# Attention probabilities turned by VectorE in 32x32 blocks and put in order through DRAM, in place of TensorE turns

## What was changed

Piece C goes. When the probabilities of a head are ready, VectorE turns them in blocks of 32x32 (each block in place within its own partitions) and writes the result to `s_sb[:, 1, :]`. SyncE moves that through DRAM: one store of 640 KB, a wait for it, and four loads, which bring the blocks to the partitions where they belong, into `s_sb[:, 0, :]`. ScalarE then puts the columns in order with one copy to `att_t`, in unit 16 + 3h behind the two tanh of that unit. Product D stands in the same unit as before. The scores of the next head no longer wait for the turned copy, but for VectorE's reading of the last scores.

```diff
-    ATT.setdefault(ATT0 + 3 * _h + 2, []).append(("C", _h))
...
-AO = [0, 512, 896, 1152]
-AT_AT = [(4, 0), (5, 0), (6, 0), (6, 256)]
+IN_ORDER_AT = {ATT0 + 3 * _h + 3: _h for _h in range(HEADS)}
+TURN_AT = {ATT0 + 3 * _h + 6: _h for _h in range(HEADS)}
...
-        att_t = s_sb[:, 1, :]
+        moved = s_sb[:, 0, :].rearrange("p (a t j) -> p t a j", a=4, j=32)
+        att_t = s_sb[:, 1, :].rearrange("p (t q) -> p t q", q=P)
...
+            def turn(h):
+                n = line.part * HEADS + h
+                sp.wait_ge(vector_done, line.at(f"turned{h}"))
+                sp.dma_start(att_dram[n % 2], s_sb[:, 1, :]).then_inc(att_out, 16)
+                sp.wait_ge(att_out, 16 * (n + 1))
+                for b in range(4):
+                    sp.dma_start(s_sb[32 * b:32 * b + 32, 0, :].rearrange("i (a f) -> i a f", a=4),
+                                 att_dram[n % 2].rearrange("(a i) f -> i a f", a=4)[:, :, 320 * b:320 * b + 320]
+                                 ).then_inc(att_in, 16)
+
             for g in range(2, TOTAL):
+                line.begin(g // NU)
+                if g % NU in TURN_AT:
+                    turn(TURN_AT[g % NU])
...
+                            if k in IN_ORDER_AT:
+                                h = IN_ORDER_AT[k]
+                                act.wait_ge(att_in, 64 * (l * HEADS + h + 1))
+                                op(att_t.rearrange("p t (a j) -> p t a j", a=4), moved, labels=(f"att{h}",))
...
-                        elif job == "C":
-                            for (bank, c0), o, w in (((4, 0), 0, 512), ((5, 0), 512, 384), ((6, 0), 896, 384)):
-                                op(att_t[:, o:o + w], ps[:, bank, c0:c0 + w], labels=(f"att{h}",), needs=(f"C{h}",))
...
-                    free = (f"C{h - 1}", f"D{h - 1}") if h else ()
+                    free = (f"D{h - 1}",) if h else ()
...
                     op(lambda: dve.scalar_tensor_tensor(s0, s1, rc[:, 4 + qb:5 + qb], s0, ALU.mult, ALU.add),
-                       f"probs{h}", independent=min(qb, 1))
+                       independent=min(qb, 1))
+
+                op(lambda: dve.transpose(s_sb[:, 1, :].rearrange("p (b t i) -> p t b i", b=4, i=32),
+                                         s_sb[:, 0, :].rearrange("p (t b i) -> p t b i", b=4, i=32)), f"turned{h}")
...
-                        pe.wait_ge(scalar_done, line.at(f"att{h - 1}"))
+                        pe.wait_ge(vector_done, line.at(f"sc_freeB_{h - 1}"))
...
-                elif job == "C":
-                    pe.wait_ge(vector_done, line.at(f"probs{h}"))
-                    for kb in range(TB):
-                        bank, c0 = AT_AT[kb]
-                        for qb in range(kb, TB):
-                            c = c0 + P * (qb - kb)
-                            s0 = SO[qb] + P * kb
-                            i = pe.transpose(ps[:, bank, c:c + P], s_sb[:, 0, s0:s0 + P], ident[:])
-                    line.done(i, f"C{h}")
                 elif job == "D":
...
-                            c = AO[kb] + P * (qb - kb)
-                            i = pe.matmul(misc[:, P * qb:P * qb + P], att_t[:, c:c + P], v_sb[:, kb, P * h:P * h + P],
+                            i = pe.matmul(misc[:, P * qb:P * qb + P], att_t[:, SO[qb] // P + kb], v_sb[:, kb, P * h:P * h + P],
```

More of the change, by code:

```diff
@@ L433, in build @@
         wsbs_dram = nc.dram_tensor("wsbs_dram", (DEPTH, 2, P, S), F32).ap()
+        att_dram = nc.dram_tensor("att_dram", (2, P, 1280), F32).ap()
         resid_dram = nc.dram_tensor("resid_dram", (P, KD, S), F32).ap()
@@ L449, in build @@
             sem("wsbs_in"), sem("resid_out"), sem("resid_in"), sem("mem_in"))
+        att_in, att_out = sem("att_in"), sem("att_out")
         bias_in = [sem("bias_in0"), sem("bias_in1")]
@@ L1857, in _ @@
                     if k == 26:
-                        pe.wait_ge(scalar_done, line.at("att3"))
+                        pe.wait_ge(vector_done, line.at("sc_freeB_3"))
                         column_sums("mem", (), mem_sums, MB)
```

## The program it belongs to

```python
logits = jnp.einsum('bqhmd,bkhmd->bhmqk', q_blk, k) * scale + bias[None, :, None]
logits = jnp.where(visible, logits, NEG_INF)
p = jax.nn.softmax(logits, axis=-1)
attn = p[:, :, 0] - lam * p[:, :, 1]
return jnp.einsum('bhqk,bkhe->bqhe', attn.astype(v.dtype), v)
```

## Where the time went without the edit

| | before |
|---|---|
| median of 3 runs | 1756.15 us (1756.13 to 1756.55) |
| span of the profiled execution (its own time is not listed apart from the runs) | 1754.5 us |
| TensorE busy | 1746.8 us, 100% of the span |
| VectorE busy | 1269.8 us, 72% |
| ScalarE busy | 744.8 us, 42% |
| mean busy share of the DMA queue of the loads | 27.4% |
| chain that ended last, by engine | TensorE 96%, VectorE 2%, ScalarE 1% |
| ten turns and their 80 matmuls (L1751) | 10.0 us busy |
| a weight load of 1,024 KB, issue to landing (median) | 4.8 us |

### Profiler output for the unedited kernel

One profiled execution on the slowest core, in us unless ns is written; L12 is line 12 of the kernel. 1 busy time (PEld: TensorE's weight loads), 2 busy tenths in 40 slices (PEclk: granted clock), 3 DMA queues, 4 the chain that ended last, 5 costly groups with the idle time before them and its releaser, 6 DMA issues.

```text
span 1754.5 us, 21902 instructions
## 1 busy us (share of the span) xinstructions
PE 1746.8 (100%) x8231; PEld 1454.1 (83%) x8231; DVE 1269.8 (72%) x1688; ACT 744.8 (42%) x967; POOL 487.5 (28%) x204
## 2 busy tenths in 40 slices
PE   9999999999999999999999999999999999999998
PEld 7888888888888888888888888888888888888888
DVE  7998767573678777577779787665746797585585
ACT  4234654343564443343432345543445544343343
POOL 4453000103034244444133620010030333444440
PEclk9999999999999999999999999999999999999999
DMA  6532222322322332232231312223222223322321
GB/s 216 192 120 73 103 103 96 127 90 97 119 82 87 122 116 79 98 115 85 107 144 72 145 69 106 103 97 120 97 97 96 97 99 118 121 72 97 120 75 70
DMA packets 30698, 185.97 MB, mean 106 GB/s; under 512 B 3709, under 2 KB 6013, under 8 KB 10241
## 3 DMA queue, kind: packets, MB, share of 16 engines
q1 hardware_dynamic: 28380, 172.71, 27.4%
q0 software_dynamic: 1648, 11.54, 1.7%
q10 hardware_dynamic: 564, 0.33, 0.1%
HBM read 179.25 MB, written 7.68 MB: 107 GB/s over the span
## 4 chain that ended last, share of the span: by engine, by line
PE 96%; DVE 2%; issue 1%; ACT 1%; POOL 0%; DVEq 0%; POOLq 0%; ACTq 0%
PE ps L1640 28%; PE ps L1656 28%; PE ps L1641 28%; PE ps L1582 2%; PE ps L1576 2%; PE ps L1575 2%; PE ps L1739 1%; PE ps L1759 1%; DVE merged L1202 1%; DVE x_tl L985 1%; PE ps L1751 0%; PE ps L1670 0%; PE ps L1891 0%; PE ps L1884 0%; PE ps L1885 0%
## 5 line engine op out<-in xcount | busy, mean ns | idle before, releaser
L1640 PE MATMUL ps<-x_hd,w_hd 128*128 128x512 f32 x1568 | 612.8, 391 | 0.2
L1641 PE MATMUL ps<-x_tl,w_hd 128*128 128x512 f32 x1568 | 610.4, 389 | 0.0
L566 POOL TENSOR_TENSOR w_tl<-raw,w_hd 128x2048 fp32r<-128x2048 f32 x79 | 366.1, 4634 | 534.4 <-ACT w_hd L684 400.7
L684 ACT ACTIVATE w_hd<-raw 128x2048 fp32r<-128x2048 f32 (+2 forms) x159 | 298.2, 1876 | 324.8 <-PE ps L1641 240.3
L1656 PE MATMUL ps<-x_hd,w_tl 128*128 128x512 f32 x1568 | 373.4, 389 | 0.0
L1640 PEld LDWEIGHTS ps<-x_hd,w_hd 128*128 128x128 f32 x1568 | 294.4, 188 | 62.5 <-issue 0.8
L1656 PEld LDWEIGHTS ps<-x_hd,w_tl 128*128 128x128 f32 x1568 | 294.1, 188 | 61.0
L1641 PEld LDWEIGHTS ps<-x_tl,w_hd 128*128 128x128 f32 x1568 | 294.4, 188 | 60.3
L1640 PE MATMUL ps<-ring_hd,w_hd 128*128 128x512 f32 (+1 forms) x640 | 241.1, 381 | 0.0
L1641 PE MATMUL ps<-ring_tl,w_hd 128*128 128x512 f32 (+1 forms) x640 | 239.8, 379 | 0.0
L1347 DVE SCALAR_TENSOR_TENSOR merged<-merged 128x512 f32<-128x512 f32 x44 | 183.3, 4166 | 20.7 <-ACT merged L684 20.3
(11 more groups left out here) (227 smaller groups left out, 1646.1 us busy)
## 6 DMA issues: line engine op xcount, KB each, us to landing
raw<-units SPq DMA_DIRECT2D x154, 1024.0 KB, 4.8
bias_t<-bias_tiles POOLq DMA_DIRECT2D x8, 256.0 KB, 5.5
cg<-mem_t POOLq DMA_DIRECT2D x2, 1024.0 KB, 6.8
resid<-x_t POOLq DMA_DIRECT2D x1, 2048.0 KB, 8.2
resid_dram<-resid POOLq DMA_DIRECT2D x1, 2048.0 KB, 9.1
resid<-resid_dram POOLq DMA_DIRECT2D x1, 2048.0 KB, 8.8
out<-resid SPq DMA_DIRECT2D x7, 256.0 KB, 2.7
resid<-x_t SPq DMA_DIRECT2D x3, 512.0 KB, 9.0
```

Source lines behind the costliest of these rows:

```text
L566: line.done(pool.tensor_tensor(w_tl[:, k % 2, :], raw[:, k % 2, :], w_hd[:, k % 2, :].bitcast(F32), ALU.subtract), of_unit("tail", g))
L684: line.done(act.activation(out, in_, func, **kw), *labels)
L1640: pe.matmul(dst, w_hd[:, slot, w], hd[:, src, :], start=kc == 0, stop=False)
L1641: i = pe.matmul(dst, w_hd[:, slot, w], tl[:, src, :], start=False, stop=False)
```

## A guess before measuring

TensorE was taken to bound the kernel where the change acts. The sum was 1756.15 + 9.7 (first heads' delay) - 6.5 (turns removed in six other heads) + 1.5 (late transfers), about 1761 us, range 1753 to 1771.

## On the chip

The edit hardly moved the run time (+0.4%).

| | before | after |
|---|---|---|
| median | 1756.15 us (5 runs, 1756.03 to 1756.55) | 1763.46 us (5 runs, 1762.6 to 1763.85) |
| ratio | | 1.004, 95% interval 1.0028 to 1.0051 |
| time and span of the profiled execution | span 1754.5 us | 1762.8 us, span 1760.8 us |
| TensorE busy | 1746.8 us | 1742.1 us |
| VectorE busy | 1269.8 us | 1283.0 us |

The kernel is slower by 7.3 us, although TensorE, which bounds it, has less to do.

The account below looks back on a forecast made before the run.

Parts of the forecast that it names:

- The removed turns: On TensorE's chain of waits, ten turns fewer per head: 1.09 us a group, 8.7 us for eight heads.
- The delay of the first head: First head of each layer: product waits for ScalarE's copy behind the tanh, starting near 208.1 us, 4.9 later; two layers +9.7.
- The allowance for transfers: Six other heads: 1 to 2 us allowed for transfers coming late behind a weight load; 1.5 in the sum.
- in the six other heads the transfers decide: Probabilities at 226.84 us, transpose 1.4, two DRAM passes at most 4.8 each: data near 237.9, just in time.
- The other side: First head: VectorE and ScalarE make up the delay, nothing waits, only removed turns count, near 1748 us; faster given 0.13.

## Afterwards

### Why the prediction was right, and what its sum lacked

**The main cause.** The change made the kernel slower by 7.3 us because in the first head of each layer TensorE waits for ScalarE's ordering copy, 5.72 and 5.37 us, since the copy stands behind the two tanh of a gate that VectorE finishes late, later still by the transpose put ahead; and then TensorE runs the product with v at the lower clock. With TensorE turning that one head again, as before, and the change kept in the three others of each layer, no product waited and the kernel took 1749.54 us: with the change the two first heads cost 13.9 us more, while the six other heads gain 6.7.

**The removed turns.** The prediction gave 1.09 us for the ten turns of a head, by the chain of waits. Right: six heads without them and without a wait brought 6.7 us, or 1.1 us each.

**The delay of the first head.** The prediction put the product's start near 208.1 us, 4.9 us later than before, by the end of the gate's tanh (204.92), 1.4 us for the transpose ahead of it on VectorE and at most 1.77 us for the copy behind it. Measured: 208.04 us, with a transpose of 1.51 us and a copy of 1.27. That the time is met so closely is in part luck: the copy was 0.5 us shorter than the bound taken for it, and the transpose, the gaps between instructions and 0.2 us by which VectorE was late already made that up. Both halves of the reason were tested. With the copy put ahead of the two tanh, the waits fell to 2.64 and 2.27 us and the time to 1756.12 us. With the transpose done twice, the first wait grew by 1.57 us and the kernel took 1768.71 us. VectorE has no idle time from its probabilities to the start of the convolution's normalisation (196.55 us), and ScalarE's part of that normalisation, for which VectorE then waits 0.77 and 0.90 us, begins only behind VectorE's first result. So what is put ahead of it on VectorE moves all that follows.

The Trainium skill, VectorE: DVE Perf Modes, "The three transpose paths", says that VectorE turns only blocks of 32x32. This case agrees: the blocks had to be brought to their partitions by a store and four loads, and with these left out the attention's values are other ones. The Trainium skill, VectorE: DVE Perf Modes, "Rules for kernel authors", gives a 128x128 turn to TensorE if PSUM will do as its place; by that rule the turns would have stayed on TensorE. The runs bear it out in the first head of each layer and not in the other six, where the change brought 6.7 us: VectorE's turn of the ten tiles took longer (1.51 us, against 1.09 on TensorE's chain), but TensorE is the engine that bounds the kernel and VectorE had room.

**The allowance for transfers.** The sum held 1.5 us for data that comes late through DRAM. That was too much: with the store and the loads left out the kernel took 1764.32 us, no less than with them, and the copy of the first head started at 206.70 against 206.72 us. The store lands in 2.9 us and the loads in 3.3, where the prediction had allowed up to 4.8 for each pass; with the 1.77 us in which the four loads are issued the whole path is near 8 us, against 9.6 allowed. Nor did a store wait behind a weight load: in the first two heads it was issued 0.02 and 0.03 us after the end of the transpose (at 192.62 and 235.20 us). The prediction held that in the six other heads the transfers decide. They didn't: in the second head the copy (245.32 us) followed the end of the tanh (245.23) without waiting for data.

**The term that was missing.** The sum charged the wait alone. Behind it the product took 4.21 and 4.18 us in place of 2.39, at a granted clock of 0.57 against 1.00 in the same product before: 3.6 us in two layers. With 20 unread matmuls put into the wait, the copy came no earlier, but the product ran in 2.50 us at a granted clock of 1.00 and the kernel took 1759.44 us, 4.0 less. The prediction had no such term. It is larger than the one for the transfers, and so the time came out at 1763.46 us and not at 1761; that the forecast lies so near is partly luck, since a term too many and a term left out made up for each other in part. The Trainium skill, TensorE: Matmul & The Clock Gate, "What's actually happening", says that TensorE's clock has two levels and drops to the lower one when the engine has been idle; by that rule a wait can cost more than its length. The traces agree for these two waits, with these clocks and times; behind a wait of 2.64 us, in the kernel with the copy put ahead of the tanh, the clock was still at 1.00.

**The other side.** The prediction named, as the strongest way to a faster kernel (1748 us), that VectorE and ScalarE make up the first head's delay, because the old copies are gone from ScalarE. They didn't: ScalarE had idle time ahead of the normalisation in both kernels (1.43 us before, 6.16 us after), so work taken from it there brings nothing. The order of VectorE's work set when the normalisation began.

With the measured sizes the sum is 1756.15 + 8.9 for the two first heads (the waits of 5.72 and 5.37 us less the 1.09 us of each head's own removed turns) - 6.5 + 3.6 = 1762.1 us, against 1763.46 measured. The profiled execution, from which the sizes come, took 1762.8 us; what is left of the difference stays open.

### What to carry to other kernels

When work leaves the engine that bounds a kernel, ask for each instance what the replacement queues behind on the engines that take it: the same copy had 1.3 us to spare in one head and came 5.7 us late in another, because one more stage stood ahead of it. An average over the instances hides that, and one instance that waits can cost more than several win; here leaving the first head as it was turns a loss of 7.3 us into a gain of 6.7. And a wait of TensorE is to be charged with the slower matmuls behind it, not only with its own length.

### What the runs showed of the hardware that was not expected

The clock doesn't follow the length of the wait alone. In one execution of the kernel with the copy ahead of the tanh, a product behind 2.64 us of waiting ran at a granted clock of 1.00 (2.50 us), and one behind 2.27 us at 0.59 (4.00 us). The times of that kernel spread over 4.3 us (1753.12 to 1757.44), while the changed kernel with its first-head waits filled with matmuls stayed between 1759.09 and 1759.69 in ten. Nor is the clock the same behind equal waits: behind 5.72 us in the changed kernel the first product averaged 0.57 (4.21 us), and behind 5.73 us in the kernel without the store and the loads 0.50 (4.64 us). What decides it in a given execution these runs don't settle.

In the first head the 640 KB went to DRAM and back, with a wait between, from 192.62 us to about 202 us at the latest. In none of the eight heads of the changed kernel did ScalarE's copy wait for them.
